# Expert rows gathered in quarters and turned on VectorE instead of TensorE, in a mixture-of-experts encoder block

### What is the reference?

```python
xs = h[slot_tok].reshape(n_blocks, MOE_BLOCK, D)        # D = 1024, rows of one expert
def expert_block(args):
    xb, e = args
    g = xb @ w_gate[e] + b_gate[e]                      # 1024 x 1024
    u = xb @ w_up[e] + b_up[e]
    return clamped_swiglu(g, u) @ w_down[e] + b_down[e]
ys = lax.map(expert_block, (xs, block_e)).reshape(P, D)
ys = (ys.astype(jnp.float32) * slot_gate[:, None]).astype(h.dtype)
return jnp.zeros_like(h).at[slot_tok].add(ys)
```

### What does the change do?

GpSimd reads the slot table four times more, onto four groups of 32 partitions, works out indices of quarter rows (four times the row, plus the number of the partition group), and gathers with four to six indirect transfers of 128 pieces of 1 KB. VectorE turns the gathered block in 32 by 32 blocks straight into `xT`, then multiplies `xT` by the gain in place. With that, partition p of `xT` holds the features 8p to 8p+7 instead of p, p+128 and so on, so the gate and up weights are loaded with `(p k)` for `(k p)`, and the gain comes in that order too. The transposes on TensorE are gone in all turns but the first.

```diff
@@ weights, SyncE
-                        src = gate_up_part(io, c, e)
-                        dst = piece(s)
+                        dst, src = piece(s), gate_up_part(io, c, e).rearrange("one (p k) n -> p (one k) n", p=P)
@@ table, indices and gather, GpSimd
                 def slots(i, row, at):
+                    n = groups(at)
+                    for a in range(QUARTERS):
+                        pool.dma_start(tab_q[a * SUB:(a + 1) * SUB, i, 0:n],
+                                       io["table_u"][bass.ds(row, n * SUB), :].rearrange("(b j) c -> j b c", j=SUB))\
+                            .then_inc(tab_in, 16)
                     pool.dma_start(tab[:, i, :], io["table_u"][bass.ds(row, P), :]).then_inc(tab_in, 16)
...
+                def index(i, at):
+                    n = groups(at)
+                    nc.gpsimd.tensor_scalar(from_quarter[:, i, 0:n], tab_q[:, i, 0:n, 0], quarter_no[:, 0:1],
+                                            quarter_no[:, 1:2], ALU.mult, ALU.add).then_inc(indexed, 1)
+
+                def gather(i, at):
+                    for b in range(groups(at)):
                         pool.indirect_dma_start(
-                            out=x_rows[0:n, 1, :], out_offset=None, in_=io["rows"],
-                            in_offset=bass.IndirectOffsetOnAxis(ap=more_of(i, at)[0:n, 0:1], axis=0),
-                            bounds_check=token_last, oob_is_err=False).then_inc(xb_in, 16)
+                            out=x_quarters[:, b * QW:(b + 1) * QW], out_offset=None,
+                            in_=io["rows"].rearrange("r (a c) -> (r a) c", a=QUARTERS),
+                            in_offset=bass.IndirectOffsetOnAxis(ap=from_quarter[:, i, b:b + 1], axis=0),
+                            bounds_check=quarter_last, oob_is_err=False).then_inc(x_in, 16)
...
                 def fetch(b):
                     slots(b % 3, rows_of(b), b)
-                    pool.wait_ge(tab_in, 16 * b)
+                    pool.wait_ge(tab_in, 16 * (QUARTERS + 1) * b)
+                    index(b % 3, b)
+                    pool.wait_ge(indexed, b)
+                    if b == 1:
+                        pool.wait_ge(x_done, 3)
+                    else:
+                        pool.wait_ge(x_turned, b - 1)
+                    gather(b % 3, b)
@@ VectorE
+                def turn_x(b, at, more):
+                    n = groups(at)
+                    dve.wait_ge(x_in, more * (16 * groups(TURNS)) + 16 * (1 + groups_to(min(at, TURNS - 1)))
+                                + (16 * groups(TURNS) if at == TURNS else 0))
+                    v.transpose(xT[:, :, 0:n * SUB].rearrange("p k (b j) -> p b k j", j=SUB),
+                                x_quarters[:, 0:n * QW].rearrange("p (b i k) -> p b k i", b=n, k=DC)).then_inc(x_turned, 1)
+                    dve.wait_ge(x_turned, b)
+                    w = WIDTHS[at] if at < TURNS else LEFT_W
+                    v.tensor_tensor(xT[:, :, 0:w], xT[:, :, 0:w], spread(g_row[:], w), ALU.mult).then_inc(x_out, 1)
...
                     turn(at, WIDTHS[at], e)
                     if at + 1 < TURNS:
-                        x_copies(at + 1, at + 1)
+                        turn_x(at + 1, at + 1, 0)
@@ TensorE
                     gate_up(at, at, WIDTHS[at], 0)
-                    if at + 1 < TURNS:
-                        transpose_x(at + 1, at + 1)
                     if tall(at):
                         down_turned(at)
                     else:
                         down(at, at, 0)
```

More of the change, by code:

```diff
@@ L60 @@
 WMAX = 192
+QUARTERS = 4
+SUB = P // QUARTERS
+QW = D // QUARTERS
 HF = FF // 2
@@ L891, in _ @@
                     .then_inc(w_out_in, 16)
-                for dst, src in ((keep["g_ffn"][:], io["g_ffn"]),
+                for dst, src in ((keep["g_ffn"][:], io["g_ffn"]), (keep["g_row"][:], io["g_row"]),
+                                 (keep["quarter_no"][:], io["quarter_no"]),
                                  (w_router[:], io["router_w"][0].rearrange("(k p) n -> p k n", p=P)),
@@ L913, in _ @@
                             sp.dma_start(keep["ring_head"][:, c],
-                                         gate_up_part(io, c, e).rearrange("one (k p) n -> p (one k) n", p=P))\
+                                         gate_up_part(io, c, e).rearrange("one (p k) n -> p (one k) n", p=P))\
                                 .then_inc(keep["w_here"][c], 16)
@@ L1275, in _ @@
                         v.tensor_reduce(stack[:], ident[:].rearrange("p (c e) -> p e c", e=E), AX.X, ALU.add)
-                        dve.wait_ge(route_in, 176)
+                        dve.wait_ge(route_in, 208)
                         v.tensor_tensor(w_router[:], w_router[:], spread(keep["g_ffn"][:], E), ALU.mult)\
@@ L1609, in parts, with groups, groups_to @@
     return 8 if width <= TALL else 4 if width <= P + 32 else 2
+def groups(at):
+    return -(-WIDTHS[at] // SUB) if at < TURNS else LEFT_W // SUB
+def groups_to(at):
+    return sum(groups(a) for a in range(1, at + 1))
 def gate_up_part(io, c, e):
@@ L1640, in experts @@
         x_rows = m.sb("x_rows", [P, 2, D])
+        x_quarters = x_rows[:].rearrange("p s d -> p (s d)")
         biasT = m.sb("biasT", [P, E, 2 * FC])
@@ L1672, in experts @@
         yT_more = m.sb("yT_more", [P, DC, P // DC])
+        tab_q = m.sb("tab_q", [P, 3, WMAX // SUB, 2], U32)
+        from_quarter = m.sb("from_quarter", [P, 3, WMAX // SUB], U32)
+        quarter_no, g_row = keep["quarter_no"], keep["g_row"]
         gu_bank = m.ps("gu_bank", [P, 2, 512])
@@ L1695, in experts @@
         xb_in = m.sem("xb_in")
+        indexed = m.sem("indexed")
+        x_turned = m.sem("x_turned")
         x_done = m.sem("x_done")
-        xb_done = m.sem("xb_done")
         x_out = m.sem("x_out")
-        xb_out = m.sem("xb_out")
         bias_set = m.sem("bias_set")
@@ L1747, in load @@
                     if c < 4:
-                        src = gate_up_part(io, c, e)
-                        dst = piece(s)
+                        dst, src = piece(s), gate_up_part(io, c, e).rearrange("one (p k) n -> p (one k) n", p=P)
                     else:
-                        src = io["w_down"][bass.ds(e, 1), (c - 4) * HF:(c - 3) * HF, :]
                         dst = down_part(at, c - 4)
-                    sp.dma_start(dst, src.rearrange("one (k p) n -> p (one k) n", p=P)).then_inc(w_here[s], 16)
+                        src = io["w_down"][bass.ds(e, 1), (c - 4) * HF:(c - 3) * HF, :].rearrange("one (k p) n -> p (one k) n", p=P)
+                    sp.dma_start(dst, src).then_inc(w_here[s], 16)
                 def wait_free(at, c):
@@ L1820, in _ @@
                 part_last = {n: pool.to_reg((SEQ + TRASH) * n - 1) for n in (8, 4, 2)}
+                quarter_last = pool.to_reg(SEQ * QUARTERS - 1)
                 def slots(i, row, at):
+                    n = groups(at)
[3 more added lines that the diff above has]
+                            .then_inc(tab_in, 16)
                     pool.dma_start(tab[:, i, :], io["table_u"][bass.ds(row, P), :]).then_inc(tab_in, 16)
@@ L1828, in slots, with gather_first @@
                                 .then_inc(tab_b_in, 16)
-                def gather(i, at):
+                def gather_first():
                     pool.indirect_dma_start(
                         out=x_rows[:, 0, :], out_offset=None, in_=io["rows"],
-                        in_offset=bass.IndirectOffsetOnAxis(ap=tab[:, i, 0:1] if at else keep["first_tab"][:, 0, 0:1], axis=0),
+                        in_offset=bass.IndirectOffsetOnAxis(ap=keep["first_tab"][:, 0, 0:1], axis=0),
                         bounds_check=token_last, oob_is_err=False).then_inc(x_in, 16)
-                    if wide(at):
-                        n = P // parts(WIDTHS[at])
+                    n = P // parts(WIDTHS[0])
+                    pool.indirect_dma_start(
+                        out=x_rows[0:n, 1, :], out_offset=None, in_=io["rows"],
+                        in_offset=bass.IndirectOffsetOnAxis(ap=keep["first_tab"][:, 1, 0:1][0:n], axis=0),
+                        bounds_check=token_last, oob_is_err=False).then_inc(xb_in, 16)
+                def index(i, at):
[4 more added lines that the diff above has]
+                    for b in range(groups(at)):
                         pool.indirect_dma_start(
-                            out=x_rows[0:n, 1, :], out_offset=None, in_=io["rows"],
-                            in_offset=bass.IndirectOffsetOnAxis(ap=more_of(i, at)[0:n, 0:1], axis=0),
-                            bounds_check=token_last, oob_is_err=False).then_inc(xb_in, 16)
+                            out=x_quarters[:, b * QW:(b + 1) * QW], out_offset=None,
+                            in_=io["rows"].rearrange("r (a c) -> (r a) c", a=QUARTERS),
+                            in_offset=bass.IndirectOffsetOnAxis(ap=from_quarter[:, i, b:b + 1], axis=0),
+                            bounds_check=quarter_last, oob_is_err=False).then_inc(x_in, 16)
                 def rows_of(b):
```

(57 more changed lines are left out.)

### What does the profiler show before the change?

How to read it: one execution, slowest core, us unless ns; L and a number is a source line. 1 busy time by engine, 2 the same in 40 slices (tenths; PEclk the granted TensorE clock), 3 DMA queues, 4 the chain that set the end, 5 groups by cost and what they waited for, 6 DMA issues and landing times.

```text
span 2233.1 us, 38440 instructions
## 1 busy us (share of the span) xinstructions
PE 2181.6 (98%) x15711; PEld 1719.1 (77%) x15711; DVE 808.1 (36%) x2535; ACT 477.5 (21%) x1311; POOL 241.9 (11%) x306
## 2 busy tenths in 40 slices
PE   8998999999998999999999999999999999999997
PEld 4554566666665887777999999998788788878876
DVE  4556655555556222222222222222222222222222
ACT  3333545454453000000111111110000010000000
POOL 1000000000001121111122221110000000000000
PEclk9999999999998899999999999999999999999999
DMA  4000500000005977888788888899989998998981
GB/s 166 29 1 0 173 11 29 32 30 30 29 16 197 324 236 253 279 286 291 266 304 298 319 316 306 313 315 329 347 310 337 331 334 312 329 343 295 336 327 21
DMA packets 213827, 491.39 MB, mean 220 GB/s; under 512 B 25397, under 2 KB 29173, under 8 KB 213472
## 3 DMA queue, kind: packets, MB, share of 16 engines
q1 hardware_dynamic: 194128, 449.30, 55.4%
q0 software_dynamic: 17904, 39.43, 7.2%
q10 hardware_dynamic: 1616, 0.14, 0.1%
HBM read 463.50 MB, written 29.23 MB: 221 GB/s over the span
## 4 chain that ended last, share of the span: by engine, by line
PE 66%; issue 0%; DMA 0%; POOL 0%; ACT 0%; DVE 0%; POOLq 0%
PE gu_bank L2174 43%; PE ya_bank L2234 14%; PE ya_bank L2206 6%; PE yb_bank L2247 1%; PE xa_bank L2144 1%; PE xb_bank L2152 0%; PE xa_bank L2188 0%; DMA x_rows<-ffn_rows,first_tab 0%; PE ya_bank L2223 0%; POOL out_y L1894 0%; PE yb_bank L2193 0%; ACT y_rows L1957 0%; DVE y_rows L2043 0%; PE yb_bank L2261 0%; PE yb_bank L2258 0%
## 5 line engine op out<-in xcount | busy, mean ns | idle before, releaser
L2174 PEld LDWEIGHTS gu_bank<-xT,ring_head 128*128 128x128 f32 x4096 | 487.6, 192 | 4.7 <-issue 4.6
L2174 PE MATMUL gu_bank<-xT,ring_head 128*128 128x128 f32 (+8 forms) x4096 | 490.3, 282 | 0.8 <-issue 0.8
L2174 PEld LDWEIGHTS gu_bank<-xT,ring 128*128 128x128 f32 x4096 | 478.9, 191 | 6.3 <-issue 6.3
L2174 PE MATMUL gu_bank<-xT,ring 128*128 128x128 f32 (+8 forms) x4096 | 481.3, 280 | 0.0
L1997 DVE TENSOR_SCALAR g_in<-gu_bank,bias_cur 128x128 f32<-128x128 f32 (+10 forms) x256 | 91.9, 359 | 650.3 <-PE gu_bank L2174 649.9
L1943 ACT ACTIVATE sig<-g_in 128x128 f32<-128x128 f32 (+10 forms) x256 | 80.9, 316 | 829.9 <-DVE g_in L1997 829.9
L2234 PE MATMUL ya_bank<-ring,hidden 128*128 128x512 f32 x352 | 153.2, 593 | 0.0
L2234 PE MATMUL ya_bank<-ring_head,hidden 128*128 128x512 f32 x352 | 153.2, 593 | 0.0
L587 PE MATMUL proj_bank<-w_in_sb,normT 128*128 128x512 f32 (+3 forms) x384 | 128.2, 487 | 0.0
L2043 DVE TENSOR_TENSOR y_rows<-ya_bank,b_row 128x512 f32<-128x512 f32 x46 | 29.7, 686 | 268.8 <-PE ya_bank L2234 257.4
L2234 PEld LDWEIGHTS ya_bank<-ring,hidden 128*128 128x128 f32 x352 | 66.1, 190 | 79.0 <-issue 76.9
(11 more groups left out here) (371 smaller groups left out, 2408.4 us busy)
## 6 DMA issues: line engine op xcount, KB each, us to landing
ring_head<-in_w_gate SPq DMA_DIRECT2D x32, 2048.0 KB, 9.1
ring_head<-in_w_up SPq DMA_DIRECT2D x32, 2048.0 KB, 14.2
ring<-in_w_down SPq DMA_DIRECT2D x32, 2048.0 KB, 11.7
ring<-in_w_gate SPq DMA_DIRECT2D x32, 2048.0 KB, 8.5
ring<-in_w_up SPq DMA_DIRECT2D x32, 2048.0 KB, 13.9
ring_head<-in_w_down SPq DMA_DIRECT2D x32, 2048.0 KB, 11.5
b_row<-in_b_down SPq DMA_DIRECT2D x32, 512.0 KB, 13.7
xt<-in_x SPq DMA_DIRECT2D x8, 512.0 KB, 3.6
```

Source lines behind the costliest of these rows:

```text
L2174: last = nc.tensor.matmul(gu_bank[:, f % 2, i * 256:i * 256 + width], w[:, k, c * P:(c + 1) * P], xT[:, k, 0:width], start=(k == 0), stop= ...
```

### How fast was the old version?

| what | value |
|---|---|
| time, median of 3 runs | 2236.62 us (2235.69 to 2237.2) |
| profiled execution, its span | 2233.1 us |
| PE busy | 2181.6 us (98%) |
| DVE busy | 808.1 us (36%) |
| ACT busy | 477.5 us (21%) |
| POOL busy | 241.9 us (11%) |
| transfers | 213827 packets, 491.39 MB, mean 220 GB/s |
| of them q1 (hardware_dynamic) | 194128 packets, 55.4% of 16 engines' span |
| of them q0 (software_dynamic) | 17904 packets, 7.2% |

### What happened to the run time?

Faster: a run takes 1.5% less time than it did.

The changed kernel takes 2202.68 us (median of 4 runs, 2199.66 to 2204.19) against 2236.15 us of the kernel before in the same comparison: 33.5 us less, a ratio of 0.9849 with a 95% interval of 0.9835 to 0.9863. The prediction was 2206 us, 2199 to 2222.

What follows compares the result with a forecast made beforehand. The prediction took TensorE to bound the expert turns, with VectorE's work and the gathers off the chain. Its sum was 2236.6 - 35.1 + 3 = 2205 us; it predicted 2206 us, range 2199 to 2222 us.

Steps and rivals of the forecast that it cites:

- 35.1 us off the chain: TensorE's expert turns: transposes removed from 31 turns save 27.0 us, those of rows past 128 in 14 wide turns 8.1 us.
- 0.3 us a turn, 3 us in all: Nine tall turns: the first down product waits for VectorE's last hidden chunk, which the transposes had covered; time given back.
- seven steps at 3.80 us for sixteen, 1.7 us: Tall down product: its eighth step would start 1.7 us after the last gate product, the hidden chunk ready after 1.9 us.
- VectorE's new work: Turn and multiplication of gathered rows fall into VectorE's 11.75 us idle during the down product, so not on the chain.
- the estimate of 3 to 5: VectorE's turn of 1024 to 1536 elements a partition plus multiplication: 3 to 5 us, from 1.29 us for 1024 elements.
- the strongest way to the other side: DMA in 17 narrow turns, engines 92% busy: a fifth more transfer makes PE wait, about 2250 us; slower overall had 0.07.
- a tenth more in a turn: Narrow turns: transfers growing by a tenth raise busy engines from 39.4 to 43.3 us, mostly hidden by the ring's lead.
- Its turn of 42.8 us: Length the prediction gave a narrow turn, with transfer engines busy for 39.4 us of it.
- The new order of the weights: Gate and up weight loads: another reading order, named within the DMA risk beside small packets, without a size of its own.
- The prediction's 32.1 us: Whole kernel: the forecast net gain, 35.1 us off the chain less 3 us coming back in the tall turns.

### Why was the prediction right?

The main cause of the gain: TensorE was busy without a break in the expert turns, the transposes of gathered rows stood in its order, and taking them out shortens the turns by their time. With idle transposes put back in the same places and all else of the change kept, the kernel took 2235.1 us against 2236.0 us of the kernel before; from the first gate product to the last turn's down product it went from 1440.60 us back to 1473.87 us. That is the whole gain.

- *Eight transposes of 0.87 us in 31 turns, eight narrow ones (of the rows past 128) of 0.58 us in 14: 35.1 us off the chain.* Right. By the trace it is 27.1 us and, with 0.58 to 0.62 us for the narrow ones, 8.3 us. Missed was that the narrow ones also lengthen the down product behind them: 13.93 us against 13.73 us in six turns, and in eight tall ones by as much (in one of 132 rows the first 32 products took 3.80 us, each later 16 took 1.80 us). At 0.2 us in 14 turns that is 2.8 us more.
- *In nine tall turns the transposes had covered the wait for the last hidden chunk; 0.3 us a turn, 3 us in all, come back.* The mechanism was right and the size too small. The weight loads sat idle 2.2 us in nine waits for VectorE's hidden chunk, and with the transposes put back the row names no idle time. But the products around the stand are further apart too: in the last tall turn the first 32 down products take 4.04 us for 3.58, and over all nine it is about 0.46 us a turn, 4.1 us. The 0.3 us also rested on seven steps at 3.80 us for sixteen, 1.7 us; that row has the 0.2 us of the narrow transposes in it, and at 1.80 us for eight steps the seven take 1.6 us.
- *VectorE's new work falls into its idle time.* Right. In a turn of 128 rows VectorE's turn of 1024 elements takes 2.02 us and the multiplication 1.22 us, 3.2 us within the estimate of 3 to 5, and 8.87 us of idle time are left. With VectorE's turn done three times over the kernel took 2202.59 us, the same as with one.
- *The transfers are the strongest way to the other side.* They came closer and did not bind: their engines' share in the narrow turns rose from 0.92 to 0.94. The forecast there, perhaps a tenth more in a turn, was too dark: the bytes of the whole kernel grew from 491.39 to 491.51 MB. Its turn of 42.8 us stands in no row either: a narrow turn took 43.2 us before and 42.3 us after (28.59 and 13.73 us). With the table reads and gathers made twice the share was 0.99, and the kernel took 2202.13 us.
- *The new order of the weights.* It was named as a risk, and TensorE waited for no weights in that order. Put alone into the kernel before it cost 8.2 us, 5.3 of which are narrow transposes that load every eighth column (0.97 us for eight, where contiguous ones took 0.58 us). In the changed kernel only turn 0 has such transposes, so the price isn't paid.

The sum by the trace: 27.1 + 8.3 + 2.8 - 4.1 = 34.1 us. In the profile of the changed kernel turn 0's gate and up products ran 0.8 us longer than with the transposes put back (40.90 and 40.12 us); their first 15 us had a granted clock of 0.83 in the changed kernel and of 0.89 with the transposes put back. That leaves 33.3 us, and 33.3 us were measured between these two kernels. The prediction's 32.1 us came within 1.4 us of the measured 33.5 us partly by luck: 2.8 us that it missed on one side, 1.1 us of the wait and 0.8 us of turn 0 on the other.

There is luck in the rest too. The 33.35 us by which the stretch from turn 0 to the last turn got shorter are as much as the medians differ by, though what lies outside is not alike. The end comes 25.4 us after the last turn's first down product in the profiles of the kernel before and of the one with the weight order alone, 22.4 us in the changed kernel and with the transposes put back. Turn 0 starts at 733.8 to 738.6 us in the six profiles. Take the stretch off the medians and 762.2 us are left before, 762.1 us after, so start and end cancel. The prediction looked at neither, and with one profile of each kernel no cause is claimed.

### What carries over to other kernels?

Where one engine is busy all the time, the price of an instruction is what it moves the engine's order on by, and moving it to an engine that idles at that moment gains that, even if the other engine needs nearly four times as long (3.2 us against 0.87 us). Look on both sides of it: the narrow transposes also made the product behind them 0.2 us longer. Before such a move, look for what the moved instructions had been covering: here a wait for the last hidden chunk, which gave back 0.46 us in each tall turn, twice the idle time that the profile names. And transfers at 94 to 99% of their engines held nothing back in this kernel, where weights are asked for long ahead (up weights of one narrow turn: asked for at 1637.62 us, landed at 1653.68, first read from 1679.91 on); what counts is whether anyone waits for them.

### What did the runs show of the hardware?

- The record of one 128 by 128 float32 transpose lasts 273 ns, yet eight move TensorE's order on by 0.87 us, 0.109 us each, as they overlap. The Trainium skill, "TensorE: Matmul & The Clock Gate", section "Part 4: PE-mode transpose", has about 275 ns for one of bf16 in a kernel's context. This case's float32 duration agrees; for a sum, the step is what is wanted, and it is 0.4 of it.
- Transposes of few rows are not cheap. Eight of 4 to 44 rows take 0.58 to 0.62 us, and a down product behind them takes 0.2 us more, whether its products have 512 columns or 130 to 140.
- A wait inside a stream of products costs more than its idle time: 0.46 us on the chain, where the weight loads sat idle 0.24 us and the products 0.04 us.
- Loading stationary data at a stride of 32 bytes took a median of 200 ns for 137 in the narrow transposes; in the full ones the load's shortest time is 186 ns for 139, hidden behind the matmuls. The Trainium skill, "SBUF — State Buffer", section "Specifications (TRN2)", says that an access which crosses to a new 16-byte line each time pays for it. The direction agrees; the runs show a factor of 1.3 to 1.5 and not the cause.
- VectorE's turn of 1024 float32 elements a partition, read at a stride of 32 bytes, took 2.02 us, 1.97 ns an element, where the multiplication beside it took 1.2 ns. The Trainium skill, "Vector Engine (DVE) Microarchitecture Reference", section "3.8 The reshape front-end and per-opcode configuration", has one element a cycle in each lane; at the 0.96 GHz of the Trainium skill's "VectorE: DVE Perf Modes", section "Specifications", that would be an estimate of 1.07 us. The measurement decides: about half that rate here. Whether the stride or the four-byte type does it was not tried.
